# Queries and scores of heads 2 to 7 computed between the picks of layer 0

## The diff under test

The list for layer 0 is written anew. Heads 0 and 1 have their queries and scores ahead of the picks. From head 2 on, a head's queries stand on PE after a part of the picks, and its scores one part later; the parts become 4, 8, 16, 24, ... 88, 128. A new entry "take" says where ACT copies a head's queries out of PSUM, which PE skips. DVE takes the dot products of picks 0 to 3 before it routes head 1 (it did after). The exponentials of a head's top scores are issued only in the part that begins with its round's first pick.

```diff
-PART_ENDS = [[4, PICKS[0]], [2, 8, 12, PICKS[1]]]
+PART_ENDS = [[4, 8] + [8 * n for n in range(2, 2 * PEER_HEADS - 4)] + [PICKS[0]], [2, 8, 12, PICKS[1]]]
...
-DOTS_AHEAD = {(1, 1): 2, (1, 2): 4}
-ROUTING = [[("pq", 0), ("sc", 0), ("pq", 1), ("pq", 2), ("sc", 1), ("pq", 3), ("sc", 2), ("pq", 4), ("sc", 3), ("exp", 0),
-            ("pq", 5), ("sc", 4), ("exp", 1), ("gate", 0), ("pq", 6), ("sc", 5), ("add", 0), ("pq", 7), ("sc", 6), ("sc", 7),
-            ("gate", 1), ("add", 1)],
+DOTS_AHEAD = {(0, 1): 4, (1, 1): 2, (1, 2): 4}
+LATER = [("pq", 2), ("gate", 1), ("add", 1), ("take", 2), ("sc", 2), ("gate", 2), ("add", 2), ("exp", 1)]
+for _h in range(3, PEER_HEADS):
+    LATER += [("pq", _h), ("gate", 2 * _h - 3), ("add", 2 * _h - 3), ("take", _h), ("sc", _h), ("gate", 2 * _h - 2), ("add", 2 * _h - 2)]
+ROUTING = [[("pq", 0), ("take", 0), ("sc", 0), ("pq", 1), ("take", 1), ("sc", 1), ("exp", 0), ("gate", 0), ("add", 0)] + LATER,
...
-                    if name == "add":
+                    if name == "add" or (l == 0 and name == "pq"):
                         continue
...
-                    bank = bank_of(name, l, n)[:, 0:T].rearrange("p (b t) -> p b t", b=2)
-                    if name == "pq":
+                    bank = bank_of("pq" if name == "take" else name, l, n)[:, 0:T].rearrange("p (b t) -> p b t", b=2)
+                    if name == "take":
...
-                    if own and EARLY_ROUNDS[l] <= r + 1 < ROUNDS[l]:
+                    if own and own[0] == ks.start and EARLY_ROUNDS[l] <= r + 1 < ROUNDS[l]:
...
-                if name not in ("exp", "gate"):
+                if name not in ("exp", "gate", "take"):
```

## The computation

```python
def block(xb):
    q = (xb @ w_q).astype(jnp.float32).reshape(PEER_BLOCK, PEER_HEADS, 2, PEER_HALF)
    s = jnp.einsum('phcd,hckd->phck', q, keys)
    sv, si = lax.top_k(s, PEER_TOPK)
    cand = (sv[:, :, 0, :, None] + sv[:, :, 1, None, :]).reshape(PEER_BLOCK, PEER_HEADS, -1)
    cand_idx = (si[:, :, 0, :, None] * PEER_KEYS + si[:, :, 1, None, :]).reshape(PEER_BLOCK, PEER_HEADS, -1)
    top_s, top_pos = lax.top_k(cand, PEER_TOPK)
    experts = jnp.take_along_axis(cand_idx, top_pos, axis=-1)
    g = jax.nn.softmax(top_s, axis=-1)
    act = jax.nn.gelu(jnp.einsum('phkd,pd->phk', u[experts], xb).astype(jnp.float32))
    return jnp.einsum('phk,phkd->pd', (g * act).astype(v.dtype), v[experts])
```

## The kernel as it stood

| what | value |
|---|---|
| time, median of 3 runs | 697.23 us |
| profiled execution, its own time | 702.65 us |
| its span, slowest core (core 5) | 700.5 us |
| PE busy | 476.3 us (68%) |
| DVE busy | 367.4 us (52%) |
| ACT busy | 252.2 us (36%) |
| POOL busy | 172.7 us (25%) |
| DMA moved | 217.93 MB, mean 311 GB/s |
| chain that ended last | DMA 41%, PE 32%, DVE 12%, issue 8% |
| of it, gathers into the slots | 40% |

### Its profile

The page is one execution under the profiler, slowest core; times in us unless marked ns, Lnnn a source line. Parts: engine busy times, 40 slices in busy tenths (PEclk is TensorE's granted clock), DMA queues, the critical chain, the costliest instruction groups (busy, mean ns, idle before and its releaser), DMA issues.

```text
span 700.5 us, 6154 instructions; the slowest of 8 cores (686.4 to 700.5 us)
## 1 busy us (share of the span) xinstructions
PE 476.3 (68%) x1879; PEld 238.9 (34%) x1879; DVE 367.4 (52%) x951; ACT 252.2 (36%) x706; POOL 172.7 (25%) x172
## 2 busy tenths in 40 slices
PE   7999999898567476486495386386565987423333
PEld 4787656873122132132132132132121643201001
DVE  3778324762654653744743743834333438747443
ACT  4697321134242242242333332432223342524222
POOL 1000000324323223233233142152320003252420
PEclk9999999999979979979989899899999998555555
DMA  8996999979999999999999999999998999999994
GB/s 238 327 315 223 302 310 276 292 222 313 330 310 320 334 320 333 332 326 331 332 327 338 328 309 333 332 330 322 327 335 300 302 335 332 330 335 334 342 322 143
DMA packets 28930, 217.93 MB, mean 311 GB/s; under 512 B 3297, under 2 KB 3809, under 8 KB 5729
## 3 DMA queue, kind: packets, MB, share of 16 engines
q0 software_dynamic: 23040, 167.78, 72.4%
q1 hardware_dynamic: 5762, 49.70, 22.6%
q10 hardware_dynamic: 96, 0.07, 0.0%
HBM read 217.40 MB, written 0.13 MB: 311 GB/s over the span
## 4 chain that ended last, share of the span: by engine, by line
DMA 41%; PE 32%; DVE 12%; issue 8%; ACT 6%; POOL 1%; ACTq 0%; DVEq 0%; POOLq 0%
DMA slots<-uv,route 40%; PE ps_lg L1577 10%; PE ps_mm L1497 4%; PE ps_mm L1385 2%; PE ps_mm L1321 1%; ACT L789 1%; PE ps_mm L1327 1%; PE ps_lg L1572 1%; PE ps_mm L1324 1%; ACT diag L797 1%; PE ps_mm L1508 1%; ACT gates L790 1%; DVE product L1161 1%; DVE route L1134 1%; DVE route L1137 1%
## 5 line engine op out<-in xcount | busy, mean ns | idle before, releaser
L1577 PE MATMUL ps_lg<-slots,diag 128*128 128x512 f32 x508 | 252.6, 637 | 138.9 <-ACT diag L797 137.5
L1161 DVE SCALAR_TENSOR_TENSOR product<-slots,h_rows 128x1024 bf16<-128x1024 f32 x160 | 194.1, 1225 | 241.9 <-DMA slots<-uv,route 241.9
L625 POOL DMA_INDIRECT slots<-uv,route x160 | 168.2, 1051 | 453.8 <-PE ps_lg L1577 270.0
L1577 PEld LDWEIGHTS ps_lg<-slots,diag 128*128 128x128 f32 x508 | 95.0, 200 | 295.2 <-ACT diag L797 206.3
L789 ACT ACTIVATE gates<-dots 128x1 f32<-128x1 f32 x160 | 32.0, 200 | 262.1 <-DVE product L1161 259.6
L1572 PE MATMUL ps_lg<-slots,diag 128*32 128x256 f32 x256 | 32.8, 626 | 61.8 <-ACT diag L797 61.8
L797 ACT ACTIVATE diag<-cf,gates 128x128 f32<-128x128 f32 (+1 forms) x159 | 61.2, 385 | 5.2
L790 ACT ACTIVATE gates<-gates,route 128x1 f32<-128x1 f32 x160 | 47.1, 294 | 5.2
L1572 PEld LDWEIGHTS ps_lg<-slots,diag 128*32 128x32 f32 x256 | 7.1, 141 | 86.6 <-ACT diag L797 86.4
L968 DVE TENSOR_TENSOR w_lo<-ring,w_hi 128x1024 fp32r<-128x1024 f32 x24 | 28.7, 1221 | 7.9 <-ACT w_hi L659 7.8
L659 ACT ACTIVATE w_hi<-ring 128x1024 fp32r<-128x1024 f32 x24 | 24.5, 1052 | 0.7 <-DMA ring<-w 0.7
(11 more groups left out here) (231 smaller groups left out, 516.0 us busy)
## 6 DMA issues: line engine op xcount, KB each, us to landing
ring<-w SPq DMA_DIRECT2D x13, 2048.0 KB, 11.6
ring_behind<-w SPq DMA_DIRECT2D x5, 2048.0 KB, 21.5
ring<-w SPq DMA_DIRECT2D x8, 512.0 KB, 13.4
slots<-uv,route POOLq DMA_INDIRECT x160
keys<-keys_t SPq DMA_DIRECT2D x2, 1024.0 KB, 14.5
slots<-w SPq DMA_DIRECT2D x1, 2048.0 KB, 12.9
h_t<-x_t SPq DMA_DIRECT2D x2, 512.0 KB, 7.8
xo<-x SPq DMA_DIRECT2D x1, 512.0 KB, 12.6
```

What stands on the lines that cost most here:

```text
L625: pool.indirect_dma_start(out=slots[:, s * 2 * D:(s + 1) * 2 * D], out_offset=None, in_=uv[l], in_offset=bass.IndirectOffsetOnAxis(ap=idx[ ...
L1161: dve.scalar_tensor_tensor(out=product[:, k % 2, :], in0=slot(i)[0], scalar=1.0, in1=h_rows[:], op0=ALU.mult, op1=ALU.mult, accum_out=dots ...
L1577: ins = pe.matmul(ps_lg[:, half, :], diag[:, i % DIAGS, :], slot(i)[1][:, half * COLS:(half + 1) * COLS], start=(k == 0), stop=(k == last))
```

## Expected

The prediction took layer 0's picks to be bound by the gathers. Nearly all of 6.0 us of missing transfer was to come back, the 26.1 us of moved PE work to cost nothing: 691.5 us, range 689.0 to 695.0.

## Measured

Run time went down by 0.77%.

The kernel after took 694.71 us (median of 14 runs, 691.94 to 698.41), the kernel before, in 14 runs beside it, 699.53 us. The ratio is 0.9923, with a 95% interval of 0.9899 to 0.9946: 0.77% faster, 5.4 us of 699.53 (3.8 to 7.1 by the interval). The medians are 4.8 us apart; the ratio is one of means (694.44 and 699.81 us), without one run of the kernel before at 721.05 us.

What follows compares the result with a forecast made beforehand.

Steps and rivals of the forecast that it cites:

- head 1's routing and the later heads' queries: Start of layer 0's picks: the first dot product stands behind the routing, the first picks on PE behind queries, 3.74 us each.
- That the stage is bound by the gathers: Layer 0's picks: DMA busy 0.99 at 331 GB/s in 300 to 400 us; only whether a gather is always in flight counts.
- the 6.0 us of missing transfer: 140 to 160 us: 98 and 101 GB/s short of 331 for 10 us each, 1.99 MB; nearly all expected back.
- The first dot products came earlier: Layer 0, picks 0 to 3: dot products run as their slots land, some 10 us earlier, their products meeting nothing on PE.
- That four slots, given back early, carry the gathers over head 1's routing: Start of layer 0's picks: four slots come free while the other three are being filled, which should cover head 1's routing.
- That the moved queries and scores cost nothing: Between layer 0's picks: 3.74 + 0.61 us of PE for each of six heads, 26.1 us, fits where PE waits.
- The strongest danger named: Moved queries and scores hold back slots in each head: 26.1 us land, 6.0 come back, 717.3 us; chance of slower 0.06.

## Afterwards

### Why the prediction was right in direction and close in time

**The main cause: in the kernel before, the first of the seven slots came free too late to keep enough gathers in flight, and the change frees it 7.7 us earlier.** Counted from the first gather, the eighth was issued after 24.1 us in the mean of the eight cores (a second execution of the kernel before, in which both groups of four cores took the same time), and after 16.4 us with the change; two gathers were in flight at that moment on core 0 of the kernel before, four on core 2 of the kernel after. Over the 40 us from 20 us after the first gather the DMA moved 296 to 325 GB/s before and 322 to 335 after, and the sixteenth dot product starts 2.7 us earlier (56.7 against 59.4). The kernel took 694.71 us against 699.53 (ratio 0.9923, 0.9899 to 0.9946). With the change whole but for the four early dot products, the eighth gather was back at 24.1 us and the gain was gone (ratio 1.0023).

**It takes both parts of the change.** The four early dot products alone: 705.62 us, ratio 1.0104, as their gates stood behind head 1's exponentials and the eighth gather moved to 32.0 us. With the gates freed too, but TensorE still at later heads' queries: ratio 1.0034, eighth gather at 24.1 us. The new order alone, with TensorE idle for 17.75 us: ratio 1.0023, eighth gather again at 24.1 us, because DVE routed head 1 first and the idle TensorE then ran its first products at the granted clock of 0.50. Only with both was it at 16.4 us. In the kernel before, two ways ended at nearly the same time: on core 0 the first gate's diagonal was ready at 141.75 us and TensorE came to it at 142.63. Shortening one of them alone gained nothing. The prediction had named both, head 1's routing and the later heads' queries.

**That the stage is bound by the gathers held.** Against the kernel before, the start of the sixteenth dot product and the time moved as follows (time: ratio less one, times the median before; the intervals are some 1 to 5 us to either side):

| kernel | 16th dot product | time |
|---|---|---|
| four early dot products alone | +8.1 us | +7.3 us |
| the same with their gates freed | +2.1 us | +2.4 us |
| new order alone | -0.8 us | +1.6 us |
| new order, head 2's queries later | -0.8 us | -0.7 us |
| both parts, heads 2 to 7 in one block | +18.4 us | +16.0 us |
| both parts (the kernel after) | -2.7 us | -5.4 us |

The two in the middle are not clear of noise; the four others went the same way in both columns.

**The step that was mis-sized: the 6.0 us of missing transfer.** The prediction expected nearly all of them back. It read 233 and 230 GB/s in two windows of the slowest core and set them against 331. That core was one of four that, in this one execution, ran 9 us longer than the others: its eighth gather came 27.5 us after the first, on cores 0 to 3 after 23.2. In a second execution of the same kernel core 0 moved 318 and 321 GB/s there and core 4 260 and 279, and the start of the sixteenth dot product, which the change brings forward, accounts for 2.7 us and not 6.0. The forecast gain (5.7 us) and the measured one (5.4) lie together in part by luck.

**What the rest is made of is known only in part.** At the twentieth gather the kernel after is 3.0 us ahead of the kernel before, at the last gather of layer 0 it is 4.1 us ahead (393.0 against 397.1 us after the first; means of eight cores, one execution each), so most of the lead is there by the twentieth and nothing of it is lost later. Against 19 other runs of the kernel before the spans fell by 3.7 us on the mean core and by 4.3 on the slowest (means of the runs), about that lead. In the two other sets of runs of the kernel before, 19 and 23, its median was 698.12 and 699.02 us, which is 3.4 and 4.3 us above 694.71; so a part of the 5.4 us may be the set of runs that stood beside the kernel after. Where the 1.1 us between the twentieth and the last gather come from was not isolated, and by one execution each they may be noise.

**The forecast time itself, 691.5 us, was 3.2 us too low.** The measured 694.71 lies 0.3 us inside the upper end of the range, 695.0. The forecast was taken from 697.23 us, the median of three runs, and 2.3 us of the 3.2 are that base: in the fourteen runs side by side the kernel before had 699.53.

**The first dot products came earlier, but not by 10 us each.** The first starts 8.3 us earlier (8.7 against 17.0 us after the first gather), the fourth only 1.6 (18.8 against 20.4), since it waits for its own gather. That was enough: with the eighth gather out at 16.4 us the DMA moved 334 and 335 GB/s from 20 to 40 us after the first gather, in the mean of the cores, where it was 296 and 303. That four slots, given back early, carry the gathers over head 1's routing held too: on core 2 the twelfth gather waited 9.62 us for its slot, and the DMA moved 328 GB/s meanwhile.

**That the moved queries and scores cost nothing held for where they were put.** In 300 to 400 us TensorE is busy 72.90 us instead of 66.32 and the gathers move 330 GB/s as before (331). From the twentieth to the last gather of layer 0 the kernel after takes 341.5 us and the kernel before 342.6. The strongest danger named, that they hold back slots, is real elsewhere: with the same work in one block behind pick 3 the eighth gather still came at 16.5 us, but the twelfth at 57.1, the DMA stood still for ten microseconds, and the kernel took 714.89 us.

### What to carry to other kernels

With a ring of slots, look at when the first slot is given back and how many transfers are in flight then: the transfer rate fell here before the queue was empty (318 and 321 GB/s on one core, 334 and 335 in the mean of the cores with the slots back early), while the DMA's busy share still said 0.96 and 0.99. A slot is given back by a chain over several engines, and where two of them are late by nearly the same amount, fixing one can show nothing or a loss, as it did here; try the pair. And read a hole in the trace on all cores before it is made the size of a gain: here the slowest core's was twice what the change could give at that place.

### What the runs showed of the hardware

- The DMA share shows a thin queue less than the rate does: in a second execution of the kernel before, core 0 had 0.99 in 150 to 160 us at 321 GB/s, and with the new order alone core 2 had 0.98 there at 297; in the full stream it is 0.99 at 330. Thinner still, the share falls too (0.80 at 260 GB/s, 0.70 at 233).
- With the queries and scores of heads 2 to 7 in one block, a gather of 1 MB issued into an empty queue was used 5.86 us later (issued 175.83, dot product 181.69, with others issued behind it), while in the stream one lands about every 3.1 us (32 gathers in 100 us). The Trainium skill, page "DMA: Bandwidth & Descriptors", the section on the anatomy of one DMA on the gpsimd path, gives each DMA a fixed cost of about 2 us, most of it the wait until the last byte is confirmed; that is the direction seen, but no run here has a gather alone, so the trace shows its size only as the sum above.
- TensorE left idle for 17.75 us, its granted clock 0.50 at the end of it, took 8.76 us for sixteen matmuls that took 7.03 us otherwise.
